# Expert up-biases: from selector products on TensorE to values that ScalarE writes into the PSUM banks

### What does this kernel compute?

```python
def clamped_swiglu(hcat):
    gate, lin = hcat[:, :D_EXPERT], hcat[:, D_EXPERT:]
    gate = jnp.minimum(gate, SWIGLU_LIMIT)
    lin = jnp.clip(lin, -SWIGLU_LIMIT, SWIGLU_LIMIT)
    return (lin + 1.0) * (gate * jax.nn.sigmoid(SWIGLU_ALPHA * gate))
...
    def expert_block(args):
        xb, e = args
        hcat = xb @ w_up[e] + b_up[e]
        return clamped_swiglu(hcat) @ w_down[e] + b_down[e]
```

### What does the change do?

The four bias products, the table, the selector and the bf16 parts go. Each expert's row of `b_up` (8 KB) is loaded into partition 0 of a 128x2048 tile, GpSimd spreads it over all partitions, and ScalarE writes it into the four up banks, 128x512 at a time (plus 1 for the linear half), before the weight products. These then add to what the bank holds, from the first one on. TensorE waits for the two written banks ahead of slot 10 and of slot 4. Expert 0 has its row loaded into all partitions by one DMA. The products of the down bias ahead of the loop move to other banks (OWN_BANK), and the writes for expert 0 wait for them.

```diff
-        braw = flat2(keep["att"])[0:96, :]
-        bparts = sb("bias_parts", [96, 2 * F], BF16)
...
-                    for g in range(3):
-                        sp.dma_start(braw[E * g:E * g + E, :], ext["expert_b_up"]).then_inc(b_in, 16)
...
-            sp.wait_ge(b_cast, 4)
-            sp.dma_start(bias_dram, bparts[:, :]).then_inc(b_out, 16)
-            sp.wait_ge(b_out, 16)
...
-            def cast_bias(r):
-                act.activation(bparts[r, :], braw[r, :], ACT.Copy).then_inc(b_cast, 1)
...
-            def rest_of_bias(g, casts):
-                r = slice(E * g, E * g + E)
-                dve.wait_ge(b_cast, casts)
-                dve.tensor_tensor(braw[r, :], braw[r, :], bparts[r, :], ALU.subtract).then_inc(b_rest, 1)
...
-                    dve.tensor_scalar(braw[:, F:2 * F], braw[:, F:2 * F], 1.0, None, ALU.add).then_inc(b_one, 1)
...
-        bsel = sb("bias_selector", [P, P], BF16)
-        brow = sb("bias_rows", [P, 512], BF16)
+        wide = sb("bias_wide", [P, 2 * F])
+        plus = sb("linear_plus", [P, 1])
...
         def load_lead_in(sp, n, e):
+            for h in range(2):
+                sp.wait_ge(seeded[h], 2 * n)
+            sp.dma_start(wide[:, :], ext["expert_b_up"][ds(e, 1), :].rearrange("a n -> (a n)").partition_broadcast(P)).then_inc(bias_in, 16)
...
             for j, (part, ee, kp) in enumerate(what):
                 if have <= 4 + j < upto:
                     load(sp, n, 4 + j, part, ee, kp)
+                    if nxt and j == 6:
+                        for h in range(2):
+                            sp.wait_ge(seeded[h], 2 * n + 2)
+                        sp.dma_start(wide[0:1, :], ext["expert_b_up"][ds(e + 1, 1), :]).then_inc(bias_in, 16)
...
-        def slot_matmuls(pe, n, j, B, it, keys, s_hi, s_lo, k0, finish=(), biased=False):
+        def slot_matmuls(pe, n, j, B, it, keys, s_hi, s_lo, k0, finish=(), seed=None, count=0):
 
             pe.wait_ge(lo_w[j % RING], nslot(n, j) + 3)
+            if seed is not None and k0 == 0:
+                pe.wait_ge(seed, count)
             for k2 in range(2):
                 k = k0 + k2
                 for i, key in enumerate(keys):
-                    first = k == 0 and not biased
+                    first = k == 0 and seed is None
                     if first:
                         pe.wait_ge(B.free_sem(key), B.before(it, key))
                     out = B.tile(key)[:, :]
                     w = slice(1024 * k2 + 512 * i, 1024 * k2 + 512 * i + 512)
-                    pe.matmul(out, s_hi[:, k, :], w_hi[:, j % RING, w], start=first, stop=False)
-                    pe.matmul(out, s_lo[:, k, :], w_hi[:, j % RING, w], start=False, stop=False)
+                    pe.matmul(out, s_hi[:, k, :], w_hi[:, j % RING, w], start=first, stop=False, skip_group_check=True)
+                    pe.matmul(out, s_lo[:, k, :], w_hi[:, j % RING, w], start=False, stop=False, skip_group_check=True)
                     ends = k2 == 1 and key in finish
-                    ins = pe.matmul(out, s_hi[:, k, :], w_lo[:, j % RING, w], start=False, stop=ends)
+                    ins = pe.matmul(out, s_hi[:, k, :], w_lo[:, j % RING, w], start=False, stop=ends, skip_group_check=True)
                     if ends:
                         ins.then_inc(B.fill_sem(key), 1)
             if not finish:
                 ins.then_inc(used[j % RING], 1)
 
-        def biases(pe, n, B0, it0, par0, B1, it1, par1):
-            U1 = [(par1, "U10"), (par1, "U11")]
-            pe.wait_ge(bias_ready, 2 * n + 2)
-            for key in U1:
-                pe.wait_ge(B1.free_sem(key), B1.before(it1, key))
-            for q in range(4):
-                rows = slice(32 * q, 32 * q + 3 * GRP)
-                B, key = (B0, (par0, f"U0{q // 2}")) if q % 2 == 0 else (B1, U1[q // 2])
-                ins = pe.matmul(B.tile(key)[:, :], bsel[rows, :], brow[rows, :], start=q % 2 == 1, stop=q % 2 == 0)
-                ins.then_inc(B.fill_sem(key) if q % 2 == 0 else bias_used, 1)
-
-        def pool_bias(pool, n, e):
-            pool.wait_ge(bias_used, 2 * n)
-            pool.tensor_copy(brow[:, :], biasb[:, ds(e // GRP, 1), :].rearrange("p a s -> p (a s)")).then_inc(bias_ready, 1)
-            pool.tensor_copy(bsel[:, :], selb[:, ds(e % GRP, 1), :].rearrange("p a s -> p (a s)")).then_inc(bias_ready, 1)
+        def pool_bias(pool, n):
+            pool.wait_ge(bias_in, 16 * n + 16)
+            pool.sem_inc(bias_begun, 1)
+            pool.partition_broadcast(wide[:, :], wide[0:1, :]).then_inc(bias_wide, 1)
+
+        def pool_bias_there(pool, n):
+            pool.wait_ge(bias_in, 16 * n + 16)
+            pool.sem_inc(bias_wide, 1)
+
+        def act_seed(act, n, B, it, par, hf):
+            act.wait_ge(bias_wide, n + 1)
+            for i in range(2):
+                key = (par, f"U{hf}{i}")
+                act.wait_ge(B.free_sem(key), B.before(it, key))
+                row = wide[:, F * i + 512 * hf:F * i + 512 * hf + 512]
+                if i == 0:
+                    act.activation(B.tile(key)[:, :], row, ACT.Copy).then_inc(seeded[hf], 1)
+                else:
+                    act.activation(B.tile(key)[:, :], row, ACT.Identity, bias=plus[:, 0:1]).then_inc(seeded[hf], 1)
+
+        def act_slot_used(act, B, it, key, r):
+            act.wait_ge(B.fill_sem(key), B.count(it, key))
+            act.sem_inc(used[r], 1)
...
-                slot_matmuls(pe, n, j, B, it, keys, X_hi[par], X_lo[par], 2 * (j - 4), keys if j == 7 else (), True)
+                slot_matmuls(pe, n, j, B, it, keys, X_hi[par], X_lo[par], 2 * (j - 4), keys if j == 7 else (), seeded[1], 2 * n + 2)
...
-                    slot_matmuls(pe, n, j, B, it, first, X_hi[1 - par], X_lo[1 - par], 2 * (j - 10))
+                    slot_matmuls(pe, n, j, B, it, first, X_hi[1 - par], X_lo[1 - par], 2 * (j - 10), first if j == 13 else (),
+                                 seeded[0], 2 * n + 4)
...
-                biases(pe, n + 1, B, it, par, B, it + par, 1 - par)
...
             split_hi(act, n, 11)
             if nxt:
+                act_seed(act, n + 1, B, it, par, 0)
                 split_hi(act, n, 12)
                 act_gated(act, B, it, par, 1)
                 split_hi(act, n, 13)
                 split_hi(act, n, 14)
             take_hi(act, B, it, (par, "A1"), a_hi, 1, hi_a)
             if nxt:
-                for j in (15, 16, 17):
-                    split_hi(act, n, j)
+                split_hi(act, n, 15)
+                act_seed(act, n + 1, B, it + par, 1 - par, 1)
+                split_hi(act, n, 16)
+                act_slot_used(act, B, it, (par, "U01"), 1)
+                split_hi(act, n, 17)
                 act_gated(act, B, it, par, 0)
                 split_hi(act, n, 18)
...
-        OWN_BANK = (2, 4, 2, 4)
+        OWN_BANK = (2, 0, 4, 2)
...
-                pool_bias(pool, n + 1, e + 1)
+                pool_bias(pool, n + 1)
...
+            act.wait_ge(plus_set, 1)
+            act.wait_ge(bd_done, 2)
+            act_seed(act, 0, pro, 0, 0, 0)
             for i in range(2):
                 take_hi(act, pro, 0, (0, f"X{i}"), X_hi[0], i, hi_x)
-            for j in range(3, 7):
+            for j in range(3, 6):
                 split_hi(act, 0, j)
+            act.wait_ge(bd_done, NT)
+            act_seed(act, 0, main, 0, 0, 1)
+            split_hi(act, 0, 6)
+            act_slot_used(act, pro, 0, (0, "U01"), 3)
...
-            dve.memset(biasb[:, :, :], 0.0).then_inc(bias_clear, 1)
...
+            pool_bias_there(pool, 0)
+            pool.partition_broadcast(le[:, 0, :], plus[0:1, 0:1].to_broadcast([1, E])).then_inc(library, 1)
             pool_gather(pool, pro, 0, (1, "M"))
-            pool.wait_ge(bias_in, 16 * BIAS_LOADS)
-            pool_bias(pool, 0, 0)
...
-            sp.wait_ge(bias_clear, 1)
-            sp.dma_start(selb[:, :, :], ext["c_selb"].bitcast(BF16).rearrange("p (e s) -> p e s", e=GRP)).then_inc(bias_in, 16)
-            for q in range(4):
-                for part in range(3):
-                    rows = slice(32 * q + GRP * part, 32 * q + GRP * part + GRP)
-                    sp.dma_start(biasb[rows, :, :], bias_dram[E * part:E * part + E, 512 * q:512 * q + 512]
-                                 .rearrange("(t i) n -> i t n", i=GRP)).then_inc(bias_in, 16)
+            sp.dma_start(wide[:, :], ext["expert_b_up"][0:1, :].rearrange("a n -> (a n)").partition_broadcast(P)).then_inc(bias_in, 16)
```

More of the change, by code:

```diff
@@ L134, in __call__, with in_projection @@
         self.eng.wait_ge(self.sem, self.base + self.n)
-def in_projection(nc, psum, ext, keep, bias_dram):
+def in_projection(nc, psum, ext, keep):
     rows, nrows = vec_rows()
@@ L200, in in_projection @@
         prevd = sem("prev_part_done")
[L201 to L205, removed]
         lora_act = sem("lora_activated")
@@ L379, in _ @@
                     parts_done(act, TDG)
[L380 to L388, removed]
                 if i == 5:
@@ L564, in _ @@
```

(45 more changed lines are left out.)

### What did one profiled run look like?

How to read it: one execution, slowest core, us unless ns; L and a number is a source line. 1 busy time by engine, 2 the same in 40 slices (tenths; PEclk the granted TensorE clock), 3 DMA queues, 4 the chain that set the end, 5 groups by cost and what they waited for, 6 DMA issues and landing times.

```text
span 1703.4 us, 33686 instructions
## 1 busy us (share of the span) xinstructions
PE 1618.4 (95%) x12595; PEld 1330.3 (78%) x12596; DVE 1433.4 (84%) x1566; ACT 1102.6 (65%) x1076; POOL 228.7 (13%) x194
## 2 busy tenths in 40 slices
PE   7999889889895999999999999999999999999996
PEld 6778777778674888888888888888888888888884
DVE  5585677776586999999999999989999999989997
ACT  5643425333423777777777777777777777777774
POOL 0001111010101111112111111111121112111110
PEclk9999999999797999999999999999999999999998
DMA  6232001000236999999999999999999999999994
GB/s 204 75 102 56 31 16 30 10 21 16 84 124 231 385 386 379 377 384 382 382 370 381 384 381 378 373 384 376 382 381 373 378 378 380 380 372 378 381 383 177
DMA packets 207311, 470.18 MB, mean 276 GB/s; under 512 B 18701, under 2 KB 29787, under 8 KB 207131
## 3 DMA queue, kind: packets, MB, share of 16 engines
q1 hardware_dynamic: 197579, 442.22, 70.2%
q0 software_dynamic: 9072, 24.65, 6.1%
q10 hardware_dynamic: 576, 2.10, 0.3%
HBM read 453.82 MB, written 23.46 MB: 280 GB/s over the span
## 4 chain that ended last, share of the span: by engine, by line
DVE 21%; PE 18%; DMA 18%; issue 6%; ACT 3%; SPq 1%; DVEq 0%; ACTq 0%; POOLq 0%
DMA w_raw<-in_expert_w_up 18%; DVE moe_w_lo L2178 15%; PE bank L2192 6%; PE bank L2195 6%; PE bank L2193 6%; ACT moe_w_hi L2174 3%; PE bank L2230 1%; SPq L1469 1%; DVE moe_linear_part L2294 1%; DVE moe_act_natural L2298 1%; DVE moe_a_lo L2241 1%; DVE moe_slot_of_token L2245 1%; DVE moe_x_lo L2241 1%; DMA moe_x_gathered<-hn_rows,moe_gather_rows 0%; DVE moe_slot_token L2255 0%
## 5 line engine op out<-in xcount | busy, mean ns | idle before, releaser
L2178 DVE TENSOR_TENSOR moe_w_lo<-w_raw,moe_w_hi 128x2048 fp32r<-128x2048 f32 x384 | 868.9, 2287 | 78.0 <-ACT moe_w_hi L2174 77.7
L2174 ACT ACTIVATE moe_w_hi<-w_raw 128x2048 fp32r<-128x2048 f32 x384 | 736.5, 1918 | 233.9 <-DMA w_raw<-in_expert_w_up 131.4
L2192 PE MATMUL bank<-moe_w_hi,moe_x_hi 128*128 128x512 f32 x1024 | 405.7, 396 | 0.6 <-DVE moe_x_lo L2241 0.6
L2195 PE MATMUL bank<-moe_w_lo,moe_x_hi 128*128 128x512 f32 x1024 | 399.9, 391 | 0.0
L2193 PE MATMUL bank<-moe_w_hi,moe_x_lo 128*128 128x512 f32 x1024 | 399.4, 390 | 0.0
L2195 PEld LDWEIGHTS bank<-moe_w_lo,moe_x_hi 128*128 128x128 f32 x1024 | 192.6, 188 | 40.9
L2192 PEld LDWEIGHTS bank<-moe_w_hi,moe_x_hi 128*128 128x128 f32 x1024 | 192.7, 188 | 39.9 <-DVE moe_x_lo L2241 1.0
L2193 PEld LDWEIGHTS bank<-moe_w_hi,moe_x_lo 128*128 128x128 f32 x1024 | 192.9, 188 | 38.2
L2192 PE MATMUL bank<-moe_w_hi,moe_a_hi 128*128 128x512 f32 x512 | 203.4, 397 | 0.9 <-DVE moe_a_lo L2241 0.9
L2195 PE MATMUL bank<-moe_w_lo,moe_a_hi 128*128 128x512 f32 x512 | 199.7, 390 | 0.0
L2193 PE MATMUL bank<-moe_w_hi,moe_a_lo 128*128 128x512 f32 x512 | 199.3, 389 | 0.0
(11 more groups left out here) (349 smaller groups left out, 2049.0 us busy)
## 6 DMA issues: line engine op xcount, KB each, us to landing
w_raw<-in_expert_w_up SPq DMA_DIRECT2D x512, 512.0 KB, 9.5
w_raw<-in_expert_w_down SPq DMA_DIRECT2D x256, 512.0 KB, 9.4
proj_w_raw<-in_w_in SPq DMA_DIRECT2D x36, 384.0 KB, 3.3
mixer_bias_table<-in_att_bias SPq DMA_DIRECT2D x16, 256.0 KB, 2.7
x<-in_w_o SPq DMA_DIRECT2D x8, 512.0 KB, 7.3
sum_rows<-x SPq DMA_DIRECT2D x5, 512.0 KB, 4.7
x<-in_x ACTq DMA_DIRECT2D x4, 512.0 KB, 5.8
x<-in_x SPq DMA_DIRECT2D x4, 512.0 KB, 4.0
```

Of the source, the lines that this page charges most:

```text
L2174: act.activation(w_hi[:, j % RING, :], raw[:, j % RAW, :], ACT.Copy).then_inc(hi_w[j % RING], 1)
L2178: eng.tensor_tensor(w_lo[:, j % RING, :], raw[:, j % RAW, :], w_hi[:, j % RING, :].bitcast(F32), ALU.subtract)\
L2192: pe.matmul(out, s_hi[:, k, :], w_hi[:, j % RING, w], start=first, stop=False)
L2195: ins = pe.matmul(out, s_hi[:, k, :], w_lo[:, j % RING, w], start=False, stop=ends)
```

### What were the times without the change?

| | before |
|---|---|
| median of 3 | 1706.54 us (1703.04 to 1706.55) |
| profiled execution | 1705.18 us, span 1703.4 us |
| TensorE busy | 1618.4 us (95%) |
| VectorE busy | 1433.4 us (84%) |
| ScalarE busy | 1102.6 us (65%) |
| GpSimd busy | 228.7 us (13%) |
| memory traffic | 470.18 MB, 379 GB/s in the expert loop |

### Faster or slower?

The kernel now needs 0.63% more time.

The kernel after takes 1714.24 us (median of 5, 1713.47 to 1718.53), the kernel before, with the runs made beside it, 1704.9 us (median of 5). The ratio is 1.0063, with a 95% interval of 1.0052 to 1.0074: slower, by 9.3 us between the medians and by 9 to 13 us by the interval.

A forecast was written before the change was run, and what follows sets the result against it. TensorE was taken to set the expert loop's pace, with VectorE 92% busy and DMA saturated at 379 GB/s. 1706.5 less 8 (products) less 1 (table work) gave 1697.5, predicted as 1698 us, range 1683 to 1750.

The forecast's parts named there:

- the removed products as a gain: Expert loop, TensorE: dropping four bias products saves 0.52 us per expert, 16.6 us over 32; half, 8 us, counted.
- The spread: GpSimd, each expert after the scatter lands: 3.6 to 5.4 us, just fitting the 4.9 us before TensorE waits.
- The way to 1740 us: Expert loop: spreading takes 8 us, ScalarE then TensorE stand 3 us per expert, half regained; slower had chance 0.40.
- ScalarE's writes: Expert loop: four writes of about 0.58 us per expert; two end at about 1006.5, 1.1 us before TensorE's slot 10.
- The lead-in: Ahead of the experts: the projection's table work goes, mostly hidden, counted as a gain of 1 us.

### Why was the prediction wrong?

Forecast were 1698 us, within 1683 to 1750, with a chance of 0.47 for faster and 0.40 for slower; measured were 1714.24 us, ratio 1.0063 (1.0052 to 1.0074). That this time lies in the range is luck: the range reached so far because of a way to slower that didn't come about, and the real one was not in the prediction.

**The main cause is the row load.** Each expert's 8 KB bias row goes into one partition as one packet, which takes 0.32 us of one of the 16 DMA engines; the experts follow each other every 35.62 us where they did so every 35.33 us, and 30 such intervals make 8.8 us. Shown both ways: the kernel before plus 31 such loads that nobody reads took 1717.0 us (ratio 1.0070, 1.0044 to 1.0096), and the kernel after with the same bytes in 16 packets over 16 partitions took 1706.8 us (1.0014, 1.0003 to 1.0025). The weights of an expert are 12.58 MB, 786 KB for each engine. By bytes the row is 0.07% of an expert; on the engine that gets it, it is 1.0%, and a slot (1 MB of weights) is complete when the last engine has brought its part. That last part came 1.33 us behind the one before in the kernel after (median over the slots of experts 10 to 31), 0.39 us in the kernel before and 0.19 us with the row in 16 packets; and in each of the last 22 experts the row's packet stood right behind that last part. The packet records name no engine, so that it is the same one each time is inferred from this; but 1.33 us are four rows' worth, which different engines in turn would hardly build up. The size is not fully explained: in the kernel before plus row loads the last twenty intervals are 35.84 us where they were 35.36 us, 0.5 us for a packet of 0.32 us. The Trainium skill, "DMA: Bandwidth & Descriptors", section "Why a DMA increments its semaphore by 16 and not by 1", has a rule for it: a load from the SP queue runs on the largest number of engines, 16 at most, that divides the outermost dimension of both its sides, on the lowest-numbered ones, and a contiguous row spreads over them only if it is split first. The single packet of 8192 bytes agrees, as does the 16-fold landing of the split row; the numbering no run here shows.

**The step that failed: the removed products as a gain.** The prediction read TensorE as the pace-setter, because it was busy for all of 400 us, priced the four removed bias products at 16.6 us and counted on half, 8 us, because the transfers were saturated too. It should have counted on nothing. A kernel with no bias products, no writes, no spread and no row loads in the loop took 1706.6 us (1.0016, 1.0004 to 1.0028), at 35.31 us from expert to expert where the kernel before has 35.33 us. The transfers set the pace at 379 GB/s, and TensorE had filled its time just to that pace. The sign was in the trace of the kernel before: 379 GB/s at a DMA share of 1.04, beside ScalarE's waits for landing weights (120.1 us for the up weights between 600 and 1600 us). Time that TensorE saved came back as waiting: in the kernel after with the row in 16 packets it waited 16.7 us ahead of slot 10, the first slot that adds to written banks, where the kernel before waited 0.0 us.

**The missing term.** The prediction names saturated transfers and has no term for the one transfer that the change adds; with that transfer in 16 packets instead of one, the ratio to the kernel before fell from 1.0063 to 1.0014.

**The spread was mis-sized, to no effect.** The copy of the row to all partitions on GpSimd was taken for 3.6 to 5.4 us; it takes 2.29 us undisturbed and 2.67 us on average, so it fits, as forecast. That it holds up VectorE wasn't foreseen: its subtractions that make the low parts of the weights rise from 2287 to 2336 ns on average, 18.6 us in all. With the spread left out they fell to 2284 ns and the time stayed at 1715.3 us, so it costs nothing at this pace. The way to 1740 us that the prediction described, a spread of 8 us, didn't come about.

**ScalarE's writes** into the banks took 0.60 and 0.67 us where 0.58 us was forecast. They were to end 1.1 us before TensorE needs them, but TensorE waited for them, 26.3 us in all ahead of slot 10. That wait was slack showing up at the nearest dependency: with the first half's writes left out it fell to 8.1 us there and grew elsewhere, at 1718.0 us.

**The lead-in**, the part ahead of the experts without the bias table, was counted as a gain of 1 us. The profiled executions differ by 1.3 us there, but executions with the same lead-in differ among themselves by up to 5 us, so a gain of this size isn't shown.

### What carries over to other kernels?

When the transfers are saturated, price a small load by the engines that it runs on and not by its bytes: 8 KB in one packet cost 0.3 to 0.5 us per expert, and 128 KB spread over 16 engines take 0.35 us at 379 GB/s. Where two resources both look full, count the work taken off one of them as worth nothing until the other has been shown to have room; here 16.6 us of TensorE were worth 0. And a wait that explains the whole loss to the microsecond is no proof: the pipeline collects its slack at whichever dependency comes first, so take that dependency away and see if the time moves.

### What did the runs show of the hardware?

- One packet of 8192 bytes into one partition took 318 ns on average amid saturated weight loads; 16 packets of 512 bytes took 28 ns each. The first raised the load's semaphore in 2 steps, the second in 16.
- One such packet per expert, between 12 MB of weights, left the last of a weight slot's 32 parts 1.33 us behind the one before it, where it was 0.39 us without the rows and 0.19 us with the row in 16 packets.
- A GpSimd spread of 2048 float32 values to 128 partitions took 2.29 us alone, 2.8 to 4.0 us where it began while a VectorE subtraction of 128x2048 (a low part of the weights) was running. Such a subtraction, with both inputs in SBUF, that began during the spread ended 2.0 us after it, at 3.56 us instead of 2.29 us in the case shown; another operation on two SBUF inputs (128x512) rose from 0.68 to 2.05 us in 11 such meetings. The split of the gathered rows, which reads one input from a PSUM bank, stayed at 0.68 us in 12. The Trainium skill, "SBUF — State Buffer", section "Who interferes with whom", says that a VectorE instruction with two SBUF inputs contends with a GpSimd instruction that reads SBUF, and that whichever starts first blocks the other until it is done; the trace agrees.
- ScalarE wrote 128x512 float32 from SBUF into a bank in 0.60 us, and in 0.67 us with a bias column.
